# A diffusion step's last experts and output tiles: another order of matmuls and loads, and three engines for the final norm

### What does this kernel compute?

```python
h2 = ln_plain(x) * (1 + sc2) + sh2
# hier_moe: each token goes to its top 2 of 32 gated-MLP experts
for e in range(N_EXPERTS):                       # 1024 -> 256 -> 1024
    hid = silu(t @ exp_w_gate[e]) * (t @ exp_w_up[e])
    y = y + comb[:, e:e + 1] * (hid @ exp_w_down[e])
x = ln_affine(DEEPNORM_ALPHA * x + g2 * y, ln2_g, ln2_b)
```

### Which lines change?

The last expert's gate and up weights are asked for ahead of expert 30's down, and its down in two halves with a semaphore each. Gate_up of expert 31 is computed ahead of expert 30's hidden transpose. Residual products move to other experts, and the rows of expert 30 for tile 0 move behind the last down. ScalarE multiplies tiles 0 and 1 by `rstd`, and GpSimd adds the shift; the last tile stays on VectorE. `ss` and `rstd` get a column for each tile.

```diff
             for n in range(NBUF, NE):
-                if n == SERIAL + 1:
-                    refill_down(SERIAL)
+                if n == NE - 2:
+                    refill_down(NE - 3)
...
-                refill_down(n - 1 if n <= SERIAL else n)
+                if n != NE - 2:
+                    refill_down(n - 1)
+            sp.wait_ge(S["y_full"], NE - NBUF)
+            last_down = T["exp_w_down"][0, NE - 1].rearrange("(p h) n -> h p n", h=2)
+            for hh, landed in enumerate((ed_in[(NE - 1) % NBUF], S["down_in"])):
+                sp.dma_start(ebuf[(NE - 1) % NBUF][1][hh], last_down[hh]).then_inc(landed, 16)
...
             for i in range(TILES):
-                sp.wait_ge(S["out_ready"], i + 1)
                 if i < TILES - 1:
+                    sp.wait_ge(S["out_ready"], i + 1)
                     sp.dma_start(T["o_sample"][0, i * P:(i + 1) * P, :], fin(i, 0)).then_inc(S["out_done"], 16)
                 else:
+                    sp.wait_ge(S["last_ready"], 1)
                     sp.dma_start(T["o_prompt"][0][:, 0:HALF], fin(i, 0)[:, 0:HALF]).then_inc(S["out_done"], 16)
...
-            for i in range(TILES):
-                power(1)
+            pool.wait_ge(S["ln2_in"], 32)
+            power(1, 0)
+            for i in range(TILES - 1):
+                power(1, i + 1)
+                pool.wait_ge(S["out_scaled"], i + 1)
+                nc.gpsimd.tensor_tensor(fin(i, 0), fin(i, 0), ln2(1), ALU.add).then_inc(S["out_ready"], 1)
...
                 hidden(n)
-                if n < SERIAL and n + 1 < NE:
+                if n != SERIAL and n + 1 < NE:
                     gate_times_up(n + 1)
                 gains(n)
                 if n == NE - 1:
                     add_pair(0)
                 evict(n)
-                if n >= SERIAL and n + 1 < NE:
+                if n == SERIAL:
                     gate_times_up(n + 1)
...
-                step(ins)
-                dve.wait_ge(S["pow_done"], powers[0])
-                if i < TILES - 1:
-                    tell(V.scalar_tensor_tensor(f, f, rstd[:, 0:1], ln2(1), ALU.mult, ALU.add), "out_ready")
-                    continue
-                for h in range(2):
-                    cols = slice(h * HALF, (h + 1) * HALF)
-                    V.scalar_tensor_tensor(f[:, cols], f[:, cols], rstd[:, 0:1], ln2(1)[:, cols], ALU.mult, ALU.add)\
-                        .then_inc(S["out_ready"], 1)
+                tell(ins, "scaled")
+            dve.wait_ge(S["pow_done"], powers[0])
+            for h in range(2):
+                cols = slice(h * HALF, (h + 1) * HALF)
+                V.scalar_tensor_tensor(f[:, cols], f[:, cols], rstd[:, CTX:CTX + 1], ln2(1)[:, cols], ALU.mult, ALU.add)\
+                    .then_inc(S["last_ready"], 1)
...
-                if n + 1 < NE:
-                    act.wait_ge(S["xTe_full"], n + 2)
-                    tokens((n + 1) % 2, S["xTe_ready"])
+                for m in {SERIAL: (SERIAL + 1, SERIAL + 2)}.get(n, (n + 1,) if n < SERIAL else ()):
+                    act.wait_ge(S["xTe_full"], m + 1)
+                    tokens(m % 2, S["xTe_ready"])
...
-            act.wait_ge(S["out_ready"], TILES + 1)
+            for i in range(TILES - 1):
+                act.wait_ge(S["pow_done"], OTHER_POWERS + i + 1)
+                act.wait_ge(S["scaled"], i + 1)
+                A_(fin(i, 0), fin(i, 0), ACT.Copy, scale=rstd[:, i:i + 1]).then_inc(S["out_scaled"], 1)
+            act.wait_ge(S["last_ready"], 2)
...
-                    pe.wait_ge(S["alpha_ready"], 1)
-                    residual(0, 1)
-                if n < SERIAL:
+                if n != SERIAL and n + 1 < NE:
                     next_gate_up(n + 1)
-                if n == NE - 1:
-                    pe.wait_ge(S["y_ready"], NE - 1)
-                    for h in range(2):
-                        add_rows(0, 0, h)
                 hidden(n)
                 if n + 2 < NE:
                     next_tokens(n + 2)
-                if n == CHECK:
+                if n == CHECK - 4:
+                    pe.wait_ge(S["alpha_ready"], 1)
+                    residual(0, 1)
+                elif n == CHECK - 3:
+                    residual(1, 1)
+                elif n == CHECK:
                     residual(1, 0)
-                elif n == CHECK + 1:
-                    residual(1, 1)
                 elif n == SENT:
+                    residual(2, 0)
+                next_down(n)
+                if n == SERIAL:
                     pe.wait_ge(S["xTe_ready"], NE)
                     residual(0, 0)
-                elif n == SENT + 1:
-                    residual(2, 1)
-                next_down(n)
-                if n >= SERIAL and n + 1 < NE:
                     next_gate_up(n + 1)
             for i in range(TILES):
                 if i == TILES - 1:
-                    residual(2, 0)
-                if i:
-                    for h in range(2):
-                        add_rows(0, i, h)
+                    residual(2, 1)
+                for h in range(2):
+                    add_rows(0, i, h)
```

More of the change, by code:

```diff
@@ L153 @@
 STEPS = [x for j in range(len(PROJ)) for x in AFTER[j]]
+OTHER_POWERS = 3 * TILES + sum(kind in ("kprep", "qprep", "gout") for kind, a in STEPS)
 FILL_START = 6
@@ L446, in program @@
             "settled mod_stored mod_in gate2_in slots_done round_done weights_asked weights_full "
-            "w_step cleared zeros_y tok_in sel_ready alpha_ready acc_full gate_in up_in ctx_added").split()}
+            "w_step cleared zeros_y tok_in sel_ready alpha_ready acc_full gate_in up_in down_in scaled out_scaled last_ready ctx_added").split()}
         x_in = [sem(f"x_in{i}") for i in range(TILES)]
-        xr_in = [sem(f"xr_in{i}") for i in range(TILES)]
         fin_in = [sem(f"fin_in{i}") for i in range(TILES)]
@@ L683, in _, with power @@
             asked = [0]
-            def power(n):
+            def power(n, at=0):
                 asked[0] += 1
                 pool.wait_ge(S["pow_asked"], asked[0])
-                nc.gpsimd.tensor_tensor(rstd[:, 0:n], ss[:, 0:n], const("mhalf", 0, n), ALU.pow)\
+                nc.gpsimd.tensor_tensor(rstd[:, at:at + n], ss[:, at:at + n], const("mhalf", 0, n), ALU.pow)\
                     .then_inc(S["pow_done"], 1)
@@ L1075, in _ @@
                     main.wait_read(dve, "wo", n, i)
-                    dve.wait_ge(xr_in[i], 16)
+                    dve.wait_ge(x_in[i], 32)
                     step(V.scalar_tensor_tensor(x1(i)[:, cols], xr(i)[:, cols], ALPHA, x1(i)[:, cols],
@@ L1265, in _ @@
                 step(V.bn_aggr(mv[:, :], stats[:, :, :].rearrange("p a b -> p (a b)")))
-                ask_power(ss[:, 0:1], mv[:, 1:2], 1.0, EPS)
+                ask_power(ss[:, i:i + 1], mv[:, 1:2], 1.0, EPS)
                 for h in range(2):
@@ L1427, in _ @@
                 src = T["x_sample"][0, t * P:(t + 1) * P, :] if t < LAT_TILES else T["x_prompt"][0]
-                act.dma_start(xr(t), src).then_inc(xr_in[t], 16)
+                act.dma_start(xr(t), src).then_inc(x_in[t], 16)
             act.wait_ge(S["merged_ready"], KT)
@@ L1868, in gate_up, with down @@
                 ins.then_inc(done, 1)
-            def down(wd, done, hT_=None):
+            def down(wd, done, hT_=None, second=None):
                 hT_ = hidT if hT_ is None else hT_
                 for hh in range(2):
+                    if hh and second is not None:
+                        pe.wait_ge(second, 16)
                     for o in range(2):
@@ L1904, in next_down @@
                     pe.wait_ge(S["y_ready"], n)
-                down(ebuf[n % NBUF][1], S["y_full"])
+                down(ebuf[n % NBUF][1], S["y_full"], second=S["down_in"] if n == NE - 1 else None)
             def residual(i, h):
```

### Where does the old version spend its time?

One profiled execution on the slowest core, in us unless ns is written; L12 is line 12 of the kernel. 1 busy time (PEld: TensorE's weight loads), 2 busy tenths in 40 slices (PEclk: granted clock), 3 DMA queues, 4 the chain that ended last, 5 costly groups with the idle time before them and its releaser, 6 DMA issues.

```text
span 670.6 us, 8592 instructions
## 1 busy us (share of the span) xinstructions
PE 621.0 (93%) x3403; PEld 344.4 (51%) x3403; DVE 265.9 (40%) x593; ACT 106.6 (16%) x222; POOL 115.6 (17%) x114
## 2 busy tenths in 40 slices
PE   6999999999999999999999998999999887788994
PEld 3553355546455556555544464665566544444541
DVE  4322533145445544302224865334333232222347
ACT  2001553110032222330000021111111111111000
POOL 4000000010300000000001323334334222221102
PEclk9999999999999999999999999999999999988998
DMA  9998737344131130409995097899999999999862
GB/s 336 376 332 289 251 127 251 126 158 157 24 127 58 69 126 1 126 0 317 372 402 223 38 359 296 333 420 416 413 414 417 413 417 414 415 416 419 352 241 94
DMA packets 56200, 176.65 MB, mean 263 GB/s; under 512 B 10644, under 2 KB 12724, under 8 KB 44512
## 3 DMA queue, kind: packets, MB, share of 16 engines
q1 hardware_dynamic: 39264, 143.34, 55.4%
q10 hardware_dynamic: 11152, 24.47, 10.4%
q0 software_dynamic: 5744, 8.28, 3.5%
HBM read 174.58 MB, written 11.96 MB: 278 GB/s over the span
## 4 chain that ended last, share of the span: by engine, by line
PE 60%; DMA 22%; DVE 8%; issue 2%; POOL 2%; ACT 2%; SPq 2%; ACTq 0%; DVEq 0%; POOLq 0%
PE bank L1592 13%; PE bank L1865 11%; DMA X<-exp_w_up 8%; PE bank L1581 7%; PE bank L1766 6%; PE bank L1874 5%; DMA Y<-exp_w_up 4%; PE bank L1545 3%; DMA Y<-ln_b 3%; DMA X<-w_ada 2%; PE bank L1505 2%; DMA Y<-w_ada 2%; POOL rstd L689 2%; PE bank L1839 2%; PE bank L1733 1%
## 5 line engine op out<-in xcount | busy, mean ns | idle before, releaser
L1865 PE MATMUL bank<-X,Y 128*64 128x256 f32 x672 | 82.0, 395 | 11.8 <-DMA X<-exp_w_up 10.8
L1592 PE MATMUL bank<-Y,W 128*128 128x384 f32 x256 | 86.6, 492 | 0.0
L1865 PEld LDWEIGHTS bank<-X,Y 128*64 128x64 f32 x672 | 50.7, 137 | 48.0 <-DMA X<-exp_w_up 18.0
L689 POOL TENSOR_TENSOR rstd<-ss,cst 128x1 f32<-128x1 f32 (+3 forms) x21 | 22.6, 1075 | 295.7 <-DVE ss L822 295.7
L1592 PEld LDWEIGHTS bank<-Y,W 128*128 128x128 f32 x256 | 47.4, 190 | 36.0 <-issue 5.6
L1581 PE MATMUL bank<-W,Y 128*128 128x512 f32 x144 | 64.0, 597 | 0.0
L732 POOL DMA_INDIRECT Y<-h_rows,gidx x32 | 41.4, 1293 | 92.9 <-PE bank L1839 88.4
L1192 DVE COPY abias<-bank 128x128 f32<-128x128 f32 x32 | 9.3, 292 | 117.1 <-PE bank L1898 117.1
L1865 PE MATMUL bank<-W,Y 128*64 128x256 f32 (+1 forms) x320 | 37.2, 346 | 7.5 <-DMA W<-exp_w_up 3.9
L737 POOL DMA_INDIRECT pair_rows<-PTr,sidx x32 | 32.9, 1029 | 61.2 <-DVE PTr L1206 60.6
L1779 PE MATMUL bank<-X,Y 128*128 128x512 f32 x96 | 41.7, 594 | 1.3 <-issue 1.0
(11 more groups left out here) (232 smaller groups left out, 723.2 us busy)
## 6 DMA issues: line engine op xcount, KB each, us to landing
X<-exp_w_gate SPq DMA_DIRECT2D x22, 1024.0 KB, 22.1
X<-exp_w_up SPq DMA_DIRECT2D x22, 1024.0 KB, 26.1
X<-exp_w_down SPq DMA_DIRECT2D x22, 1024.0 KB, 26.6
Y<-w_ada ACTq DMA_DIRECT2D x16, 1024.0 KB, 8.2
W<-w_in SPq DMA_DIRECT2D x7, 2048.0 KB, 9.0
W<-exp_w_gate SPq DMA_DIRECT2D x10, 1024.0 KB, 22.1
W<-exp_w_up SPq DMA_DIRECT2D x5, 1024.0 KB, 26.7
W<-exp_w_down SPq DMA_DIRECT2D x5, 1024.0 KB, 29.7
```

What stands on the lines that cost most here:

```text
L689: nc.gpsimd.tensor_tensor(rstd[:, 0:n], ss[:, 0:n], const("mhalf", 0, n), ALU.pow)\
L1592: ins = mm(bank[:, 0:TOKENS], w[:, k, c * P:(c + 1) * P], hT[:, :, k, :], start=k == 0, stop=k == KT - 1)
L1865: ins = mm(bank[hh * 64:hh * 64 + 64, a:b], x_[:, c, h * 64:h * 64 + 64], rhs(hh), start=k == 0 and a == 0, stop=k == KT - 1, skip_group_c ...
```

### How long did it take before?

| | before |
|---|---|
| runs, us | 675.63, 674.58, 676.66 (median 675.63) |
| profiled execution's own time, us | 672.36 |
| its span, us | 670.6 |
| granted TensorE clock, share of full | 0.991 |
| PE (TensorE) busy | 621.0 us, 93% |
| DVE (VectorE) busy | 265.9 us, 40% |
| ACT (ScalarE) busy | 106.6 us, 16% |
| POOL (GpSimd) busy | 115.6 us, 17% |
| DMA mean over the span | 263 GB/s |

### What was predicted before the run?

From 622.6 us on, TensorE's order was taken to set the end. The terms -0.4 (TensorE and tail gains) and +1.0 (late shift and store) gave +0.6 us on 675.63: 676.2 us, range 674.2 to 678.0.

### Faster or slower?

New time over old: 1.0033, so close to no change.

| | before | changed |
|---|---|---|
| median of 13 runs each, us | 675.63 (673.39 to 678.55) | 677.96 (676.75 to 680.62) |
| ratio to before, 95% interval | | 1.0033 [1.0018, 1.0049] |
| profiled execution's own time and span, us | 672.36, 670.6 | 680.62, 678.9 |
| granted TensorE clock | 0.991 | 0.989 |

What follows compares the result with a forecast made beforehand.

Steps and rivals of the forecast that it cites:

- the forecast's 1 us: At the end: tile 1 ready as late as the last tile, 1 MB written instead of 512 KB, about 1 us more.
- the first identity product: On TensorE after the experts: predicted to start at about 649.7 us instead of 649.87 us, a gain of 0.1 to 0.5 us.
- The predicted gap ahead of the last down: On TensorE between last hidden and last down: about 0.9 us opens, as VectorE must first evict expert 30.
- The way to the other side: Strongest faster case: output writes overlap without cost and freed TensorE gaps move the tail 1.2 us forward, giving 674.4 us.

### Why was the prediction right on the range and the side, and what it missed?

The main cause of the measured 2.2 us (ratio 1.0033): GpSimd's 2.34 us shift of the second latent tile stands behind the last tile's power (the variance raised to -0.5) and is now the last thing that GpSimd does, and the program ends a fixed time after that. In the profiles of the kernel before, the changed one and four variants of it, GpSimd's closing instruction (DRAIN in the trace) ended 6.06 us after its last work, and the span 0.23 us later. By then SyncE had seen all the stores land, and had been through for 1.6 to 2.6 us. Counted from the first matmul of expert 29's gate_up, GpSimd's last work ended at 41.7 us before (the power) and at 43.7 us in the changed kernel (the shift): the power came 0.33 us sooner, and the shift put 2.31 us behind it.

The times bear this out. With the shift moved ahead of the last power, so that the power was last again, the kernel took 675.74 us, 0.9993 of the kernel before; with the final norm of before put back it took 675.8 us; with the changed norm alone on the kernel before, 678.24 us, 1.0035 of it; and with the shift left in its place but no store waiting for it, 677.87 us, 1.0025 of it.

The forecast was 676.2 us, 0.6 us slower, with 674.2 to 678.0 as its range; the range held the measured 677.96 us, at its very edge. That is luck in good part: the mechanism behind the forecast's 1 us was not the one that cost the time, and nothing in it spoke for the upper end of the range. Of the chances, 0.75 stood on a change within 0.3% and 0.15 on slower by more; the measured 0.33%, with an interval from 0.18% to 0.49%, lies on the border of the two. Point by point:

- Asking for the last expert's weights earlier, and for its down in halves, was said to gain nothing, since weights land ahead of their use there. Right: in the changed kernel expert 31's gate_up starts without a wait for weights, and the new order without the new norm took 0.9998 [0.9983, 1.0013] of the time before.
- The new order on TensorE was said to start the first identity product 0.1 to 0.5 us sooner. Counted from the start of expert 29's gate_up it starts after 26.9 us instead of 27.25 us, but after 27.2 us with the old norm put back: no more than 0.3 us, and nothing that shows in the time. The predicted gap ahead of the last down, in which VectorE evicts expert 30, is there (0.84 us).
- Relieving VectorE of two scalings was said to buy only 0.1 us, since TensorE finishes the last tile's sum when VectorE is ready for it. Right, and seen plainly: VectorE now waits 2.04 us for TensorE before the last tile.
- The late shift and store of the second latent tile were said to put 1 us on the end, since the store goes out with the last ones and 1 MB is then written instead of 512 KB. This step failed. The add's place and time (behind the last power, 2.34 us) and the store's place were right, and the last stores did land 0.7 us later after their issue (2.8 us instead of 2.1 us). But the forecast took the last landing for the end of the program. In the kernel before, the stores were done 1.65 us before GpSimd's closing instruction ended, and in the changed one still 1.84 us before, so no price of the later landing shows: with the store issued early the stores were done 2.58 us before it, and the span still ended 6.29 us after the add. What the shift cost is its own time at the end of GpSimd's work: 2.3 us where the forecast had 1.0 us. With the 0.3 us gained ahead of it this makes the 2.0 us between the two profiles.
- The way to the other side, 674.4 us, was that the outputs' writes overlap without cost. They did, and the time rose all the same.
- The forecast also left VectorE's last scaling, which it had placed at the same moment as GpSimd's add, at the duration of before. The scaling took 2.79 us instead of 1.42 us, its first half 2.13 us instead of 0.75 us. This was hidden as well, since the stores behind it were still done 1.84 us before GpSimd.

The profile of before held both the closing instruction and the hold-up. GpSimd's closing instruction, with its 6.65 us, stands at its end. And in the norm ahead of the experts a VectorE instruction with two inputs in SBUF, the on-chip memory, lies beside a GpSimd power:

```profile
368.10 1.27 DVE L846 SCALAR_TENSOR_TENSOR PTr<-Y,mv,X 128x1024 f32<-128x1024 f32 x1
368.26 1.53 POOL L689 TENSOR_TENSOR rstd<-ss,cst 128x1 f32<-128x1 f32 x1 [3.23 <-DVE ss L822]
```

Here VectorE started first and GpSimd was held up: a power of this size takes 0.55 us beside the last tile's scaling out of PSUM, the matmul results' memory.

On its page "SBUF — State Buffer", section "Who interferes with whom", the Trainium skill says that a VectorE instruction with two SBUF inputs contends with a GpSimd instruction that reads SBUF; by that page's "Summary: rules for kernel authors" the one that issues second is blocked until the first has finished. The traces agree: the last scaling reads two tiles from SBUF, and in each of three kernels its first half ended 0.54 to 0.55 us after the add had; the power at 368 us ended 0.4 us after VectorE's instruction had; and VectorE's instructions with one operand in PSUM ran at 1.40 us for two beside the same kind of add.

What the runs show is that the time goes with the end of GpSimd's last work, and that moving the shift ahead of the power gives it back. Why GpSimd's closing instruction takes 6.06 us behind that work was not tried. That the hold-up between VectorE and GpSimd is a shared path to SBUF, and not something else that the two share, rests on the page and on these timings.

### What carries over to other kernels?

Before work is handed to an engine, look at what ends the program, and whether the new work stands on the way to it. Here the stores had 1.65 us to spare, and GpSimd's closing instruction ended 6.06 us after GpSimd's last work, so a 2.34 us add behind that work lengthened the program by its own time. Put ahead of the small operation that the last tile waits for, the same add cost nothing. A wait at the program's end that the profile puts down to one engine can belong to another: here TensorE was named, and GpSimd came last.

Look also at where the operands of the instructions beside it lie: an add beside VectorE's instructions that read PSUM held nothing up, and beside one that reads two SBUF tiles it held that one up by 1.4 us. And relieving an engine of 2.6 us buys nothing where another engine delivers its input just in time: here TensorE's sum of the last tile.

### What did the runs show of the hardware?

- GpSimd's closing instruction ended 6.06 us after its last work in six profiles, whether that work was a power of 0.55 us or an add of 2.34 us, and whether SyncE was through 1.6 or 2.6 us before. As an estimate from the kernel before, GpSimd work that ended earlier could shorten the program by up to the 1.65 us that SyncE is ahead; no run tried it.
- GpSimd's 128x1024 float32 add took 2.34 us while it held up VectorE, which had started 0.75 us later, and 2.35 us with VectorE idle for most of it. Where VectorE's instruction with two SBUF inputs had started first, by 0.16 us, GpSimd's power of 128 values took 1.53 us instead of 0.55 us.
- ScalarE's scaling of the same 128x1024 tile by a column took 1.15 us, against 1.28 us for VectorE's scaling and shift in one instruction.
- Two profiled executions of kernels that differ by 2.2 us in the median were 8.3 us apart, and 6.3 us of that lay ahead of the change. Distances from a mark just ahead of the change agreed within 0.3 us among the kernels of a kind: 47.9 to 48.1 us with the power as GpSimd's last work, 50.0 to 50.2 us with the shift.
